# A two-layer encoder on Trainium2: each chunk takes its own gates, tile 3 of the first chunk is taken inside the attention, the value products come last in TensorE's step, and more buffers lie over a larger spill

## What was changed

- Ahead of the loop only tiles 0 to 2 of k, q, v of chunk 0 are taken; k3, q3, v3 are taken in chunk 0's steps. The waits for K, Q and V become waits by tile (`take_at[c, 'k', qt]`), with one semaphore for each tile of VA.
- In chunks 1 to 6 the filler is the chunk's own four z and the next chunk's k, q, v, in a new order; the last chunk takes its own four z in its first four steps.
- In TensorE's step the order of filler, stat, scores and value products changes: both value products stand at the end.
- The spill grows from 3 to 10 tiles of x (768 KB to 2.5 MB), and ScalarE and VectorE wait for it ahead of the loop. Its room holds a second pair of `ab`, a third `E1`, a third `spb` and the second `gb`.
- W_out lies over the first half of every row of xh1 and its load starts once all takes but two are done; the gate matrix lies over the second half.

```diff
-SPILL = 3
+SPILL = 10
+N_AB, N_E0, N_E1, N_SP, N_G = 2, 3, 3, 3, 2
-FIRST = [('k', 0), ('k', 1), ('q', 0), ('q', 1), ('v', 0), ('v', 1), ('k', 2), ('q', 2), ('v', 2),
-         ('k', 3), ('q', 3), ('v', 3)]
-REST = [('k', 0), ('k', 1), ('q', 0), ('q', 1), ('k', 2), ('v', 0), ('k', 3), ('v', 1),
-        ('q', 2), ('v', 2), ('q', 3), ('v', 3), ('z', 0), ('z', 1), ('z', 2), ('z', 3)]
-LOOP0 = [(0, 'z', 0), (1, 'k', 0), (1, 'v', 0), (0, 'z', 1), (1, 'k', 1), (1, 'k', 2), (1, 'v', 1), (0, 'z', 2),
-         (1, 'k', 3), (1, 'q', 0), (1, 'v', 2), (0, 'z', 3), (1, 'q', 1), (1, 'q', 2), (1, 'v', 3), (1, 'q', 3),
-         (1, 'z', 0), (1, 'z', 1), (1, 'z', 2), (1, 'z', 3)]
+FIRST = [('k', 0), ('k', 1), ('q', 0), ('q', 1), ('v', 0), ('v', 1), ('k', 2), ('q', 2), ('v', 2)]
+REST = [('z', 0), ('z', 1), ('q', 0), ('q', 1), ('k', 0), ('k', 1), ('v', 0), ('v', 1),
+        ('q', 2), ('z', 2), ('q', 3), ('v', 2), ('k', 2), ('v', 3), ('z', 3), ('k', 3)]
+LOOP0 = [(0, 'z', 0), (0, 'k', 3), (0, 'q', 3), (1, 'k', 0), (1, 'q', 0), (0, 'z', 1),
+        (1, 'k', 1), (0, 'v', 3), (1, 'q', 1), (1, 'v', 0), (1, 'k', 2), (0, 'z', 2),
+        (1, 'q', 2), (1, 'v', 1), (1, 'k', 3), (1, 'v', 2), (0, 'z', 3), (1, 'v', 3),
+        (1, 'q', 3)]
-TAKES = [(0, nm, t) for nm, t in FIRST] + LOOP0 + [(c, nm, t) for c in range(2, NC_) for nm, t in REST]
+TAKES = [(0, nm, t) for nm, t in FIRST] + LOOP0
+TAKES += [(c if nm == 'z' else c + 1, nm, t) for c in range(1, NC_ - 1) for nm, t in REST]
+TAKES += [(NC_ - 1, 'z', t) for t in range(NTT)]
...
+    ab += [sb(f"ab{i}", [128, 2, TT], BF16, ax) for i in range(2, 2 * N_AB)]
+    E1 += [sb(f"E1_{i}", [128, 2, TT], F32, ax) for i in range(2, N_E1)]
+    spb += [sb(f"spb{i}", [128, 2, TT], BF16, ax) for i in range(2, N_SP)]
+    G = [gb] + [sb(f"gb{i}", [128, 2, TT], F32, ax) for i in range(1, N_G)]
...
+    Wout1 = xh1[:, :, 0:D]
+    Wgate1 = xh1[:, :, D:2 * D]
...
+        e.wait_ge(p_f, len(TAKES) - 2)
+        e.dma_start(out=Wout1, in_=bwout_d).then_inc(d_wout1, 16)
         e.wait_ge(p_f, len(TAKES))
-        e.dma_start(out=Wout1, in_=bwout_d).then_inc(d_wout1, 16)
         e.dma_start(out=Wgate1, in_=gate_d[1]).then_inc(d_wgate1, 16)
...
             pe_fill(e, n, 0)
             if n < NT:
                 pe_qk(e, n, 1)
+            pe_fill(e, n, 1)
             t, _, _ = fill_step(n - 1)
             if t in stat_at:
                 pe_stat(e, t)
-            pe_fill(e, n, 1)
             if 1 <= n <= NT:
                 pe_tri(e, n - 1)
+            pe_fill(e, n, 2)
+            if n + 1 < NT:
+                pe_qk(e, n + 1, 0)
             if n >= 2:
                 pe_av(e, n - 2, 1)
-            if n + 1 < NT:
-                pe_qk(e, n + 1, 0)
-            pe_fill(e, n, 2)
             if n >= 2:
                 pe_av(e, n - 2, 0)
...
-        if par == 1 and n >= 2:
-            e.wait_ge(v_as, n - 1)
+        if par == 1 and n >= N_E1:
+            e.wait_ge(v_as, n - N_E1 + 1)
...
-        if n >= 2:
-            e.wait_ge(p_cum, n)
+        if n >= N_SP:
+            e.wait_ge(p_cum, n - N_SP + 2)
...
-        if n >= 1:
-            e.wait_ge(p_avs, n)
+        if n >= N_AB:
+            e.wait_ge(p_avs, n - N_AB + 1)
```

More of the change, by code:

```diff
@@ L82 @@
 LOADS = sorted(((c, nm) for c in range(1, NC_) for nm in 'kqvz'), key=lambda s: ready(s[0] - 1, s[1]))
-G_MOVE = (NC_ - 2) * NS + 14
 OUT0 = ((0, 1), (2, 3), (4,), (5, 6, 7))
@@ L126, in fill_step @@
     c, i = n // NS, n % NS
-    if n < 0 or c >= NC_ - 1:
+    if n < 0 or c >= NC_ or c == 0 and i >= len(LOOP0) or c == NC_ - 1 and i >= NTT:
         return None, 0, 0
+    if c == NC_ - 1:
+        return len(TAKES) - NTT + i, 0, 1
     if c == 0:
         return N0 + i, 0, 2 if TAKES[N0 + i][1] == 'v' else 1
-    t = N0 + NS + (c - 1) * len(REST)
+    t = N0 + len(LOOP0) + (c - 1) * len(REST)
     for nm, _ in REST:
@@ L238, in build_program @@
     Vt2 = [sb(f"Vt{i}", [128, 16, 128], BF16, a1) for i in range(2)]
-    at_y7 = a1[0] + (NC_ - 1) * S * 2
     y1 = sb("y1", [128, NC_, S], BF16, a1)
@@ L249, in build_program @@
     VA2 = [sb(f"VA{i}", [128, 16, 64], BF16, ax) for i in range(2)]
+    ab += [sb(f"ab{i}", [128, 2, TT], BF16, ax) for i in range(2, 2 * N_AB)]
+    E0 += [sb(f"E0_{i}", [128, 2, TT], F32, ax) for i in range(3, N_E0)]
+    E1 += [sb(f"E1_{i}", [128, 2, TT], F32, ax) for i in range(2, N_E1)]
+    spb += [sb(f"spb{i}", [128, 2, TT], BF16, ax) for i in range(2, N_SP)]
+    G = [gb] + [sb(f"gb{i}", [128, 2, TT], F32, ax) for i in range(1, N_G)]
     cx = sb("cx_sb", [128, NXB * 128], BF16, ax)
@@ L253, in build_program @@
     tri64, ones_h0, ones_h1, neg_tri64, h1_tri64 = [cx[:, i * 128:(i + 1) * 128] for i in range(NXB)]
-    Wout1 = xh1[:, 0:4, :].rearrange("p a (b n) -> p (a b) n", b=2)
-    Wgate1 = xh1[:, 4:8, :].rearrange("p a (b n) -> p (a b) n", b=2)
+    Wout1 = xh1[:, :, 0:D]
+    Wgate1 = xh1[:, :, D:2 * D]
     Wple1 = Vt2[0][:].rearrange("p (a b) n -> p a (b n)", a=2)
     xc = sb("xc", [128, NC_, TT], BF16, [at_wsl])
-    gb_y = sb("gb_y", [128, 2, TT], F32, [at_y7])
-    gb_w = sb("gb_w", [128, 2, TT], F32, [at_wsl])
     kq0 = [KT2[0], QT2[0]]
[L264 to L267, removed]
     def xap(c, tt):
@@ L296, in build_program @@
     d_xs, d_xr, d_cx = sem("d_xs"), sem("d_xr"), sem("d_cx")
-    d_va = [sem(f"d_va{i}") for i in range(2)]
+    d_va = [[sem(f"d_va{i}_{tt}") for tt in range(NTT)] for i in range(2)]
     g_init = sem("g_init")
@@ L381, in sp_va @@
         e.dma_start(out=VA2[c % 2][64:128, 4 * tt:4 * tt + 4, :],
-                    in_=Vt2[c % 2][0:64, 4 * tt:4 * tt + 4, 64:128]).then_inc(d_va[c % 2], 16)
+                    in_=Vt2[c % 2][0:64, 4 * tt:4 * tt + 4, 64:128]).then_inc(d_va[c % 2][tt], 16)
     def pool_program():
@@ L500, in pe_program @@
                 pe_rms(e, 2 * NTT - 1, 2 * t - 1, 4)
-        e.wait_ge(v_f, N0 - 2)
+        e.wait_ge(v_f, N0)
         pe_qk(e, 0, 0)
@@ L615, in pe_take @@
             e.wait_ge(d_ws[nm], 16 * (c + 1))
+            if c == 0 and N0 <= t:
+                e.wait_ge(v_xh, NC_ * (NTT + tt + 1))
             if t < N0:
@@ L666, in pe_out1 @@
             e.wait_ge(d_wout1, 16)
+            if k == 0:
+                e.wait_ge(v_f, len(TAKES))
             e.wait_ge(v_y, NTT * (NC_ - 1) + tt + 1)
@@ L680, in pe_qk @@
             e.wait_ge(a_e, 2 * n + par)
-        if n % NS == 0 and par == 0:
-            e.wait_ge(v_f, max(ready(c, 'k'), ready(c, 'q')))
+        if j == 1 and par == 0:
+            e.wait_ge(v_f, max(take_at[c, 'k', qt], take_at[c, 'q', qt]) + 1)
         for h in range(2):
@@ L708, in pe_tri @@
             for a, b in halves(j) if h == 0 else [(lo, TT)]:
-                ins = e.matmul(ps[:, 2 + h, a:b], tri, spb[n % 2][:, h, a:b], start=(j == 1), stop=True, skip_group_check=True)
+                ins = e.matmul(ps[:, 2 + h, a:b], tri, spb[n % N_SP][:, h, a:b], start=(j == 1), stop=True, skip_group_check=True)
         if j >= 0:
@@ L713, in pe_tri @@
                 e.wait_ge(d_cx, 16)
-            ins = e.matmul(ps[:, 3, s0:s0 + 128], tri64, spb[n % 2][:, 1, s0:s0 + 128], start=False, stop=True, skip_group_check=True)
+            ins = e.matmul(ps[:, 3, s0:s0 + 128], tri64, spb[n % N_SP][:, 1, s0:s0 + 128], start=False, stop=True, skip_group_check=True)
         ins.then_inc(p_cum, 1)
@@ L721, in pe_comp @@
             for h in range(2):
-                ins = e.matmul(ps[:, 2 + h, lo:TT], comp, spb[n % 2][:, h, lo:TT], start=False, stop=True, skip_group_check=True)
+                ins = e.matmul(ps[:, 2 + h, lo:TT], comp, spb[n % N_SP][:, h, lo:TT], start=False, stop=True, skip_group_check=True)
             if j >= 0:
                 s0, q0 = shared(j)
-                sp1 = spb[n % 2][:, 1, s0:s0 + 128]
+                sp1 = spb[n % N_SP][:, 1, s0:s0 + 128]
                 e.matmul(ps[:, 2, q0:q0 + 128], ones_h0, sp1, start=False, stop=True, skip_group_check=True)
@@ L741, in pe_av @@
                 e.wait_ge(v_y, c * NTT + qt)
-            if n % NS == 0:
-                e.wait_ge(v_f, ready(c, 'v'))
-                e.wait_ge(d_va[c % 2], 64 * (c // 2 + 1))
+            if j == 1:
+                e.wait_ge(v_f, take_at[c, 'v', qt] + 1)
+                e.wait_ge(d_va[c % 2][qt], 16 * (c // 2 + 1))
         else:
@@ L749, in pe_av @@
                 p0 = 64 * h
-                ins = e.matmul(ps[p0:p0 + 64, 4, a:b], Vt2[c % 2][:, 2 * sk + par, p0:p0 + 64], ab[par][:, h, a:b],
+                ins = e.matmul(ps[p0:p0 + 64, 4, a:b], Vt2[c % 2][:, 2 * sk + par, p0:p0 + 64], ab[2 * (n % N_AB) + par][:, h, a:b],
                                start=(j == 1 and par == 1), stop=(sk == 0 and par == 0), skip_group_check=True)
@@ L756, in pe_av @@
                 V = Vt2[c % 2][0:64, 2 * sk + par, 0:64] if h == 0 else VA2[c % 2][64:128, 2 * sk + par, :]
-                ins = e.matmul(ps[p0:p0 + 64, 4, q0:q0 + 128], V, ab[par][p0:p0 + 64, 1, s0:s0 + 128],
```

(49 more changed lines are left out.)

## The program it belongs to

```python
# layer 0: x = x + pool_mixer(rms_norm(x)) @ ... ; x = x + (p[0] @ ple_w[0]) * sigmoid(x @ ple_gate_w[0])
# layer 1, per core: x (2048, 1024), 16 heads of 64
kv_in = rms_norm(x, kv_norm)
k_all, v_all = jnp.split(kv_in @ w_kv, 2, axis=-1)
k_sh = rms_norm(split_heads(k_all), k_norm)
v_sh = split_heads(v_all)
h = rms_norm(x, b_norm[j])
q, z = jnp.split(h @ b_w_in[j], 2, axis=-1)
q = rms_norm(split_heads(q), b_q_norm[j])
o = stick_breaking_attention(q, k_sh, v_sh)
x = x + (o * jax.nn.silu(z)) @ b_w_out[j]
x = x + (p[i] @ ple_w[i]) * jax.nn.sigmoid(x @ ple_gate_w[i])

# stick_breaking_attention, one block of queries
logits = jnp.einsum('bhtd,bhsd->bhts', q, k) * SB_SCALE
mask = s_idx < t_idx
log_keep = jnp.where(mask, jax.nn.log_sigmoid(-logits), 0.0)
later = lax.cumsum(log_keep, axis=-1, reverse=True) - log_keep
a = jnp.where(mask, jnp.exp(jax.nn.log_sigmoid(logits) + later), 0.0)
out = jnp.einsum('bhts,bhsd->bhtd', a, v)
```

## The kernel as it stood

| | |
|---|---|
| time, median of 3 runs | 1181.17 us (1179.88 to 1181.81) |
| profiled execution, its own time | 1179.58 us |
| its span (slowest core) | 1178.5 us; the other cores 1172.4 to 1178.3 us |
| granted TensorE clock, mean of a core | 0.979 to 0.985 |
| TensorE busy | 1071.0 us (91%) |
| VectorE busy | 908.7 us (77%) |
| ScalarE busy | 846.4 us (72%) |
| GpSimd busy | 178.3 us (15%) |

### Profiler output for the unedited kernel

The page is one execution under the profiler, slowest core; times in us unless marked ns, Lnnn a source line. Parts: engine busy times, 40 slices in busy tenths (PEclk is TensorE's granted clock), DMA queues, the critical chain, the costliest instruction groups (busy, mean ns, idle before and its releaser), DMA issues.

```text
span 1178.5 us, 23328 instructions; the slowest of 8 cores (1172.4 to 1178.5 us)
## 1 busy us (share of the span) xinstructions
PE 1071.0 (91%) x6460; PEld 470.2 (40%) x6576; DVE 908.7 (77%) x1212; ACT 846.4 (72%) x1211; POOL 178.3 (15%) x224
## 2 busy tenths in 40 slices
PE   4979999998979999989989989999999998999997
PEld 1324434443345334434434434434434433333443
DVE  4766867434548998998998998998998998895332
ACT  2443332357649999899999999999999998795222
POOL 3004554276400000000000000000000000002335
PEclk9989999999989999999999999999999996899999
DMA  8996666541010000000000000000000007202223
GB/s 163 211 239 163 171 172 163 134 114 24 28 38 3 21 21 11 13 21 11 13 22 10 12 22 11 13 21 10 13 21 10 4 4 125 46 1 81 72 73 116
DMA packets 76476, 71.24 MB, mean 60 GB/s; under 512 B 47424, under 2 KB 63936, under 8 KB 75456
## 3 DMA queue, kind: packets, MB, share of 16 engines
q1 hardware_dynamic: 72176, 46.85, 14.7%
q0 software_dynamic: 3744, 22.55, 10.0%
q10 hardware_dynamic: 432, 0.35, 0.1%
HBM read 67.36 MB, written 17.56 MB: 72 GB/s over the span
## 4 chain that ended last, share of the span: by engine, by line
PE 62%; ACT 14%; issue 10%; DVE 8%; DMA 4%; POOL 1%; ACTq 0%; DVEq 0%; SPq 0%; POOLq 0%
PE ps L636 9%; PE ps L607 8%; PE ps L561 8%; ACT E L957 6%; PE ps L685 5%; PE ps L750 5%; PE ps L709 4%; ACT spb L968 4%; PE ps L671 4%; PE ps L587 3%; DMA Win<-a_w_in 3%; PE ps L632 3%; PE ps L604 2%; PE ps L722 2%; PE ps L691 2%
## 5 line engine op out<-in xcount | busy, mean ns | idle before, releaser
L957 ACT ACTIVATE E<-ps 128x1024 f32<-128x1024 f32 (+2 forms) x320 | 292.3, 913 | 35.8 <-PE ps L695 28.1
L1200 DVE SCALAR_TENSOR_TENSOR E<-E,U 128x1024 f32<-128x1024 f32 (+2 forms) x160 | 169.7, 1061 | 20.2 <-ACT E L957 17.7
L968 ACT ACTIVATE spb<-E 128x1024 bf16<-128x1024 f32 (+2 forms) x160 | 152.6, 954 | 2.8 <-DVE E L1200 2.6
L685 PE MATMUL ps<-QT,KT 64*128 64x512 bf16 (+2 forms) x640 | 113.3, 347 | 22.5 <-ACT E L957 18.3
L561 PE MATMUL ps<-xh,Win 128*128 128x512 bf16 x502 | 121.4, 395 | 12.1 <-DVE xh L1074 9.0
L750 PE MATMUL ps<-ab,Vt 128*64 128x512 bf16 (+3 forms) x704 | 117.7, 346 | 1.4 <-DVE ab L1210 0.2
L1194 DVE TENSOR_SCALAR U<-E 128x1024 f32<-128x1024 f32 (+2 forms) x160 | 99.0, 619 | 3.3 <-ACT E L957 3.3
L421 POOL DMA_DIRECT2D xh<-b_w_out x1 | 0.6, 567 | 660.9 <-PE ps L636 660.9
L444 POOL TENSOR_SCALAR wsb<-wst,vecs_sb 128x256 bf16<-128x256 f32 x128 | 78.5, 616 | 130.2 <-DMA wst<-w_kv 94.8
L709 PE MATMUL ps<-spb,cstb 128*128 128x512 bf16 (+3 forms) x324 | 76.4, 319 | 21.8 <-ACT spb L968 19.8
L1210 DVE SCALAR_TENSOR_TENSOR ab<-E,gb_y 128x1024 bf16<-128x1024 f32 (+1 forms) x67 | 78.3, 1169 | 20.7 <-ACT gb_y L983 16.4
(11 more groups left out here) (120 smaller groups left out, 1986.5 us busy)
## 6 DMA issues: line engine op xcount, KB each, us to landing
wst<-w_kv SPq DMA_DIRECT2D x64, 128.0 KB, 3.0
wst<-b_w_in SPq DMA_DIRECT2D x64, 128.0 KB, 2.9
outT<-xT_sb SPq DMA_DIRECT2D x32, 256.0 KB, 2.3
xT_sb<-xT POOLq DMA_DIRECT2D x3, 2048.0 KB, 54.5
Win<-a_w_in POOLq DMA_DIRECT2D x8, 512.0 KB, 20.2
xT_sb<-xT SPq DMA_DIRECT2D x4, 512.0 KB, 9.6
Wout<-a_w_out POOLq DMA_DIRECT2D x1, 2048.0 KB, 47.0
Wgate<-ple_gate_w POOLq DMA_DIRECT2D x1, 2048.0 KB, 75.7
```

Source lines behind the costliest of these rows:

```text
L685: ins = e.matmul(ps[:, h, lo:TT], KT2[c % 2][p0:p0 + 64, sk * 256 + par:sk * 256 + 256:2], QT2[c % 2][p0:p0 + 64, qt * TT + lo:(qt + 1) * ...
L957: e.activation(out=used(dst[:], j), in_=used(ps[:, 0:2, :], j), func=AF.Exp).then_inc(a_e, 1)
L968: e.activation(out=used(spb[n % 2][:], j), in_=used(E1[n % 2][:], j), func=AF.Ln).then_inc(a_sp, 1)
L1200: e.scalar_tensor_tensor(used(E1[n % 2][:], j), used(E1[n % 2][:], j), 1.0, used(U0[:], j), ALU.add, ALU.mult).then_inc(v_p, 1)
```

## Forecast, written ahead of the run

It took TensorE, VectorE and ScalarE to share the attention loop's limit. Savings of 8.5 us ahead of the loop, 1 in the last chunk and 9 over 7 chunks sum to 18.5, giving 1162.5 us, range 1149 to 1175.

## On the chip

New time over old: 0.9825, so faster.

The changed kernel takes 1160.48 us (median; before 1180.53 us beside it), a ratio of 0.9825 with a 95% interval of 0.9813 to 0.9836, so it is 20 to 21 us faster. In some executions the cores of one die or both ran at a lower granted clock and took longer; every ratio in this document leaves these out, while the medians include them, which raises a median by at most 0.3 us. The slowest core's span goes from 1178.5 to 1158.1 us.

The account below looks back on a forecast made before the run.

Parts of the forecast that it names:

- Three engines share the limit: Attention loop: in a steady 90.00 us chunk TensorE is busy 83.28, VectorE 84.58, ScalarE 84.88; at most about 7 slack.
- Ahead of the loop: Serial stretch before the attention loop: scores start without waiting for tile 3's k, q, v; some 8.5 us leave.
- The last chunk: First steps of the last chunk, without filler before: filling them with gates costs nothing and saves 0 to 2 us, counted 1.
- The other chunks: Attention chunks: spreading ScalarE-heavy takes, more buffers and late value products save 1.3 us each over 7 chunks, 9 us.
- The way to lose: W_out's late load stalls TensorE's queue and late value products lengthen steps by 0.15 us or more: 1190 us; slower 0.06.
- The larger spill: Copy back of spilled x: grows from 4.5 us to about 15 us, hidden because first needed much later in the tail.

## Review

### Why the prediction was right, and which of its terms were off

The forecast was 1162.5 us with a range of 1149 to 1175, made of three terms: 8.5 us ahead of the attention, 1 us in the last chunk and 9 us in the other chunks. The kernel takes 1160.48 us against 1180.53, a ratio of 0.9825 (0.9813 to 0.9836).

**Main cause.** The filler of the attention loop, that is which projection (a "take" of k, q, v or the gate z for one tile) runs in which step. Undoing this alone, with the larger spill, all buffers and the new order of TensorE's step kept, brings the kernel back to 1179.83 us (ratio 0.9986, 0.9975 to 0.9996); with it kept, and the additional buffers and the order of TensorE's step undone, the ratio is 0.9877 (0.9861 to 0.9893), about 14.5 of the 20.7 us. (The larger spill, the waits by tile and an earlier place of VectorE's value step were in both runs.) It works in two ways. Three takes leave the serial stretch ahead of the loop, where they cost 4.9 us, and as filler at most 0.8 us: with them put back the kernel took 1167.21 us. And takes with three ScalarE passes no longer stand four in a row on the last four steps of a chunk, which are all full (no part of them masked): with the same takes in an order that has such a row there again, and nothing else changed, the kernel took 1168.05 us and the six steady chunks (1 to 6) 532.1 us in place of 524.3.

**Three engines share the limit, and a steady chunk can give back little.** Right. Before, a steady chunk (one of the chunks 1 to 6) took 89.04 us with ScalarE busy for 84.08; now it takes 87.61 with 84.13. The idle time of ScalarE goes from 4.96 to 3.48 us. In the last four steps of the chunk TensorE was busy for 18.09 of 19.95 us, VectorE for 18.38 and ScalarE for 19.80, and ScalarE set their length. The Trainium skill, Perfetto Trace Analysis, section Identifying the Most-Contended Engine, takes the share of time spent executing as the measure for VectorE and ScalarE, and warns against reading TensorE's by matmul busy time. The trace agrees on ScalarE; no run here tests the point on TensorE.

**Ahead of the loop: 8.5 us forecast, as the time from tile 3's first matmul to the first score.** Over-sized by a quarter. The first score did come 7.8 us sooner after the first take (34.1 to 26.3 us, mean of the cores), but ScalarE's first softplus of the attention (spb) only 6.7. The first steps now start slower: it takes 7.3 us from the first score to the first spb in place of 6.1. TensorE waits 3.42 us for the last value take ahead of its first score, and then its granted clock falls to 0.50. Six gate matmuls between two scores take 2.77 us:

```profile
336.88 2.77 PE L639 MATMUL ps<-xh,wsl_z 128*128 128x512 bf16 x6
...
337.00:339.60 2.60, 2.60 (x9) 0.64 (x7) 0.56 (x1) 0.49 (x1) 0.00 (x0) 0.50 0.00 0
```

With tile 3 put back ahead of the loop, and the order of TensorE's step and the first filler as in the changed kernel, TensorE waits 0.69 us there, the clock stays at 1.00, and the same six take 1.46:

```profile
344.80 1.46 PE L641 MATMUL ps<-xh,wsl_z 128*128 128x512 bf16 x6
...
344.80:346.30 1.50, 1.50 (x10) 0.59 (x7) 0.78 (x2) 0.49 (x1) 0.00 (x0) 1.00 0.17 29
```

The first spb then comes 5.5 us after the first score on all eight cores. In the kernel before, where TensorE waited 1.79 us, the clock fell there too, to 0.50 from 349.70 to 351.20 on core 0. So the forecast was right on the work that leaves, and missed that the granted clock falls behind the wait. With the order of TensorE's step put back as before the stretch took 6.8 us, so up to half a microsecond may be the order's.

**The last chunk: 1 us forecast for filling its empty first steps.** The size is about right, the place is not. From the first spb of that chunk to its seventh the cores take 28.0 us before and 28.3 after (means of 8), so filling these steps neither costs nor saves anything to speak of; the chunk as a whole is 0.5 us shorter. The granted clock still falls, only later and for a shorter time, and the steps now hold four gates more.

**The other chunks: 9 us forecast, as 1.3 in each of seven.** Under-sized: 13.1 us. Chunk 0 gave 3.1 (it has 19 takes for filler in place of 20, and another order; no run takes the two apart); the six steady ones gave 1.67 each. The reason stated, that the four gates stand together on full steps where TensorE waits for ScalarE, is what the runs show: these four steps took 19.9 us before, 18.1 after, and 19.9 again with four ScalarE-heavy takes back on them (means of the six chunks). The forecast read 5.22 us for each of the four; that holds for the first two (5.18), and the other two took 4.64 and 4.86. The forecast lumped that reason with the buffers and the late value products, and these turned out to be smaller and to depend on it. With the old takes the buffers and the new order of TensorE's step together give 0.0 us in the six chunks (534.3 and 534.3); with the new ones the order gives 6.5 and the buffers 1.7 (by undoing each), both together 6.8. That order is more than the value products: in the last step of a chunk, which gives half of the order's 1.1 us, the trace shows that filler now runs ahead of a small product that has to wait, in place of behind it, so that the running sums start 0.63 us sooner and ScalarE does not wait for them. The other half, in the first two steps, was not followed.

**The way to lose: W_out late, and longer steps by the value products placed last.** Neither came. The output projection's weights (W_out) landed 2.8 us ahead of their first use on the slowest core and 1.7 us ahead on the closest one, which is little. And the new order of TensorE's step, with the value products last, does not lengthen the steps: with the old order put back the kernel took 1166.29 us.

**The larger spill: forecast as hidden, with about 15 us to read the spilled x back.** Hidden it is; reading back took 11.9 us on the slowest core, and its first reader came 19 us after it had landed.

### What to carry to other kernels

When several engines are each 92 to 95% busy in a loop, look for the stretch in which one of them is at 99%, not at the averages. Here ScalarE's instructions followed each other there without a gap and set the length of the step, additional buffers did not shorten it, and moving work out of the stretch did. Not every such row costs: a second one in the middle of the chunk was made good by the shorter steps beside it (51.5 us for the twelve middle steps with it, 51.6 without). The Trainium skill, Perfetto Trace Analysis, section Optimization Strategy, says that a kernel whose most-contended engine changes over time may gain by interleaving the regimes; here a permutation of the filler alone was worth 7.8 us, while buffers and instruction order were worth nothing in the steady chunks with the old takes. Work that is serial ahead of a loop costs its whole time there and, where the loop has idle slots, a small part of it as filler (4.9 against at most 0.8 us for three projections), so check the consumer of each piece, not of the whole tensor, for when it is really needed. And look at the granted clock behind the wait that is left: here it took back about a microsecond of the saving.

### What the runs showed of the hardware

The granted clock of TensorE falls to 0.50 in three places. At the first scores it fell on all eight cores in both kernels, where TensorE had waited 1.79 us (before) and 3.42 us (after) on core 0, and on none of the eight in the run with the old takes, which had waited 0.69 us. Behind the attention it stayed at 1.00 in both kernels and fell for about 3.5 us on all eight cores in that run, which made the part behind the last spb 1.8 us longer than before. And it falls in the last chunk in both kernels. The windows on core 0, before from 985 us and after from 976 us:

```profile
985.00:1005.00 20.00, 17.99 (x101) 7.43 (x101) 16.27 (x22) 14.62 (x18) 1.06 (x2) 0.50 0.97 163
```

```profile
976.00:986.00 10.00, 10.00 (x46) 3.40 (x44) 5.68 (x7) 4.34 (x7) 0.00 (x0) 0.56 1.07 163
```

Before, it is 0.50 of full speed, the lower of the two levels (1.2 GHz); from 977 to 985 TensorE had been busy for 5.09 of 8.00 us. After, the four steps filled with gates run at full clock, and it falls in the two steps without filler behind them, from 968 to 976 us, where TensorE is busy for 5.87 of 8.00. In a stretch at half clock a busy share says little: TensorE counts as busy for 10.00 of 10.00 us at 0.56 of its clock. In windows of a quarter of a microsecond it lasts 24 us on every core before; after, about 10 us on seven cores and 14 on core 0, whose chunk took 85.6 us in place of the others' 83.9 to 84.3. The chunk as a whole became only 0.5 us shorter than before; it also holds four gates more.

The spill of 2.5 MB was written in 9.8 us and read back in 11.9, where 768 KB had taken 3.3 and 4.5: 3.0 and 2.6 times the time for 3.3 times the bytes. Here it stayed hidden: 13 us lay between the landing of the write and the first score, and 19 us between the landing of the read and its first reader.
